# Input and first norm in one block, the even mixer's low parts moved ahead, the last expert's result by output halves

### What is the reference?

```python
def rms_norm(x, g):
    y = x * lax.rsqrt(jnp.mean(x * x, axis=-1, keepdims=True) + EPS)
    return y * g

# layer 0
h = h + even_mixer(rms_norm(h, e_norm1_g), ...)   # h @ w_in (3608 columns), then mLSTM (4 heads) and
                                                  # gated linear attention (4 heads), then @ w_out
h = h + swiglu(rms_norm(h, e_norm2_g), ...)       # d_ff 3584
# layer 1
h = h + odd_mixer(rms_norm(h, o_norm1_g), ...)    # retention and RWKV-7
h = h + moe_swiglu(rms_norm(h, o_norm2_g), ...)   # top 2 of 8 experts, d_ff 3584
return rms_norm(h, final_norm_g)

def even_mixer(h, ...):
    p = h @ w_in
    ml_qk, ml_v, ml_o, ml_if, g_q, g_k, g_v, g_r, g_low = split_cols(p, E_SPLITS)
    ml_qk = silu(causal_depthwise_conv(ml_qk, ml_conv_w, ml_conv_b))     # 4 taps
    ...                                            # ml_if (8 columns) and g_low (16 columns) are the narrow part
```

### What was edited?

`embed` now also computes the first norm, with the squares taken in four pairs as the copies come and summed by eight matmuls; the norm's own block is gone. The order of the first loads is another, and some move into the even mixer's block; where TensorE and not the whole program needs them, TensorE waits for them. In the even mixer VectorE's `lo()` calls move: the taps of each half are cut in two calls, one `lo()` stands between those of the first half, one of the two ahead of those of the second half is gone, one comes ahead of the products with the scores and one fewer behind the normalised rows. In the last expert the final four down pieces are multiplied mostly by output halves, its copies, differences, scatter and squares go by halves, the gain is multiplied in before the root is known, and the last scaling is done for one half of the tokens on ScalarE and for the other on VectorE.

```diff
@@ -233,30 +233,38 @@
 def embed(k):
 
     nc, g = k.nc, k.g
-    loaded, rest_loaded, turned, kept = k.sem("x_loaded"), k.sem("rest_loaded"), k.sem("x_turned"), k.sem("x_kept")
-    zeroed = k.sem("narrow_zeroed")
+    loaded, params_loaded, turned, kept = k.sem("x_loaded"), k.sem("params_loaded"), k.sem("x_turned"), k.sem("x_kept")
+    zeroed, squared, summed, rooted = k.sem("narrow_zeroed"), k.sem("norm1_squared"), k.sem("norm1_summed"), k.sem("norm1_rooted")
+    k.narrow_loaded, k.rest_loaded = k.sem("narrow_loaded"), k.sem("rest_loaded")
     with ExitStack() as own:
         x = k.sb("x_rows", [P, TH, D], own)
+        sq = k.h
         block = own.enter_context(nc.Block())
 
         @block.sync
         def _(sp):
             sp.dma_start(k.consts[:, 0:2 * P], g.consts[:, 0:2 * P]).then_inc(loaded, 16)
             sp.dma_start(x[:, :, :], g.x[0].rearrange("(a p) d -> p a d", p=P)).then_inc(loaded, 16)
-            sp.dma_start(k.params[:, :], g.params).then_inc(rest_loaded, 16)
-            sp.dma_start(k.consts[:, 2 * P:], g.consts[:, 2 * P:]).then_inc(rest_loaded, 16)
-            sp.dma_start(k.even_consts[:, :], g.even_consts).then_inc(rest_loaded, 16)
+            sp.dma_start(k.params[:, :], g.params).then_inc(params_loaded, 16)
+            k.load_chunks(sp, 1)
             w = g.e_w_in[0]
             sp.wait_ge(zeroed, 1)
             for at, c0, n in ((0, 2048, 4), (32, 2052, 4), (64, 3592, 16)):
-                sp.dma_start(k.narrow[:, :, at:at + n], w[:, c0:c0 + n].rearrange("(k p) c -> p k c", p=P)).then_inc(rest_loaded, 16)
-            sp.dma_start(k.gate_up[:, :], g.e_gla_gate_up[0]).then_inc(rest_loaded, 16)
-            sp.dma_start(k.router[:, :, :], g.o_moe_router[0].rearrange("(k p) e -> p k e", p=P)).then_inc(rest_loaded, 16)
-            k.load_chunks(sp, SLOTS)
+                sp.dma_start(k.narrow[:, :, at:at + n], w[:, c0:c0 + n].rearrange("(k p) c -> p k c", p=P)).then_inc(k.narrow_loaded, 16)
+            sp.dma_start(k.gate_up[:, :], g.e_gla_gate_up[0]).then_inc(k.narrow_loaded, 16)
 
         @block.scalar
         def _(act):
             act.preload_act_table_set(LN_EXP)
+            for i in range(4):
+                act.wait_ge(kept, 2 * i + 2)
+                act.activation(sq[:, 2 * i:2 * i + 2, :], k.res[:, 2 * i:2 * i + 2, :], ACT.Square).then_inc(squared, 1)
+            act.wait_ge(params_loaded, 16)
+            act.wait_ge(summed, 1)
+            act.activation(k.rstd[:, :], k.bank(0)[:, 0:T], ACT.Ln, bias=k.p("eps"), scale=1.0 / D).then_inc(rooted, 1)
+            act.wait_ge(rooted, 1)
+            act.activation(k.rstd[:, :], k.rstd[:, :], ACT.Exp, scale=-0.5).then_inc(rooted, 1)
+            act.wait_ge(rooted, 2)
 
         @block.gpsimd
         def _(pool):
@@ -269,6 +277,10 @@
                 for a in range(TH):
                     ins = pe.transpose(k.bank(kt)[:, a * P:(a + 1) * P], x[:, a, kt * P:(kt + 1) * P], k.c("ident"))
                 ins.then_inc(turned, 1)
+            for kt in range(KT):
+                pe.wait_ge(squared, kt // 2 + 1)
+                ins = pe.matmul(k.bank(0)[:, 0:T], k.c("ones"), sq[:, kt, :], start=kt == 0, stop=kt == KT - 1)
+            ins.then_inc(summed, 1)
 
         @block.vector
         def _(dve):
@@ -276,47 +288,6 @@
                 dve.wait_ge(turned, kt + 1)
                 dve.tensor_copy(k.res[:, kt, :], k.bank(kt)[:, 0:T]).then_inc(kept, 1)
             dve.wait_ge(kept, KT)
-            dve.wait_ge(rest_loaded, 16 * 8)
-
-
-def rms_norm(k, name, end, after=None):
-
-    nc = k.nc
-    squared, summed = k.sem(name + "_squared"), k.sem(name + "_summed")
-    rooted, folded = k.sem(name + "_rooted"), k.sem(name + "_folded")
-    with ExitStack() as own:
-        sq = k.sb(name + "_sq", [P, KT, T], own)
-        block = own.enter_context(nc.Block())
-
-        @block.sync
-        def _(sp):
-            k.load_chunks(sp, end)
-            if after:
-                after(sp)
-
-        @block.scalar
-        def _(act):
-            act.activation(sq[:, 0:4, :], k.res[:, 0:4, :], ACT.Square).then_inc(squared, 1)
-
-            act.wait_ge(summed, 1)
-            act.activation(k.rstd[:, :], k.bank(0)[:, 0:T], ACT.Ln, bias=k.p("eps"), scale=1.0 / D).then_inc(rooted, 1)
-            act.wait_ge(rooted, 1)
-            act.activation(k.rstd[:, :], k.rstd[:, :], ACT.Exp, scale=-0.5).then_inc(rooted, 1)
-            act.wait_ge(rooted, 2)
-
-        @block.tensor
-        def _(pe):
-            pe.wait_ge(folded, 4)
-            pe.matmul(k.bank(0)[:, 0:T], k.c("ones"), sq[:, 0, :], start=True, stop=True).then_inc(summed, 1)
-
-        @block.vector
-        def _(dve):
-
-            dve.tensor_tensor(sq[:, 4:8, :], k.res[:, 4:8, :], k.res[:, 4:8, :], ALU.mult).then_inc(folded, 1)
-            dve.wait_ge(squared, 1)
-            for i, n in enumerate((4, 2, 1)):
-                dve.wait_ge(folded, i + 1)
-                dve.tensor_tensor(sq[:, 0:n, :], sq[:, 0:n, :], sq[:, n:2 * n, :], ALU.add).then_inc(folded, 1)
 
 
@@ -507,6 +478,11 @@
 
         @block.sync
         def _(sp):
+            k.load_chunks(sp, 2)
+            sp.dma_start(k.even_consts[:, :], k.g.even_consts).then_inc(k.rest_loaded, 16)
+            sp.dma_start(k.consts[:, 2 * P:], k.g.consts[:, 2 * P:]).then_inc(k.rest_loaded, 16)
+            k.load_chunks(sp, SLOTS)
+            sp.dma_start(k.router[:, :, :], k.g.o_moe_router[0].rearrange("(k p) e -> p k e", p=P)).then_inc(k.rest_loaded, 16)
             k.load_chunks(sp, E_OUT + SLOTS)
 
         @block.gpsimd
@@ -576,6 +552,7 @@
                         ins = pe.transpose(k.bank(bank + h // 2)[:, at:at + P], src[:, a, h, :], k.c("ident"))
                 ins.then_inc(sem, 1)
 
+            pe.wait_ge(k.narrow_loaded, 16 * 4)
             for kt in range(KT):
                 pe.wait_ge(x.normalised, kt + 1)
                 ins = pe.matmul(k.bank(SMALL)[0:80, 0:T], k.narrow[:, kt, :], k.h[:, kt, :], start=kt == 0, stop=kt == KT - 1)
@@ -586,6 +563,7 @@
                 ins = pe.matmul(k.bank(LOW)[:, i * T:(i + 1) * T], k.gate_up[:, i * P:(i + 1) * P], low[:, :], start=True, stop=True)
             ins.then_inc(s.low_done, 1)
             pieces(5)
+            pe.wait_ge(k.rest_loaded, 16 * 3)
             pe.wait_ge(s.rows_ready, 2)
             for i, row in enumerate((U, MAX_M)):
                 for a in range(TH):
@@ -800,8 +778,8 @@
                 dve.tensor_tensor(half(c, 0), half(c, 0), half(gqk[:, 2:4, :], 0), ALU.mult)
                 dve.tensor_tensor(half(c, 1), half(c, 1), half(gqk[:, 0:2, :], 1), ALU.mult).then_inc(s.cross_ready, 1)
 
-            def taps(n):
-                for i in range(4):
+            def taps(n, first):
+                for i in (first, first + 1):
                     ch = (n - 1) * 4 + i
                     dve.wait_ge(s.tap_done, ch + 2 - i % 2)
                     for d in (1, 2, 3):
@@ -809,7 +787,8 @@
                                                        in1=qk[:, ch, d:], op0=ALU.mult, op1=ALU.add)
                         if d < 3 or i < 3:
                             step(ins)
-                ins.then_inc(s.conv_done, 1)
+                if first:
+                    ins.then_inc(s.conv_done, 1)
 
             kept = [0]
 
@@ -896,7 +875,9 @@
                 dve.scalar_tensor_tensor(out=wts[:, h, T:T + P], in0=b[:, P:T], scalar=cols[:, 0, 1, h:h + 1], in1=k.c("future")[:, 0:P],
                                          op0=ALU.subtract, op1=ALU.max).then_inc(s.limited, 1)
             lo()
-            taps(1)
+            taps(1, 0)
+            lo()
+            taps(1, 2)
             lo()
             dve.wait_ge(s.gqk_kept, 2)
             crosses(0)
@@ -904,8 +885,9 @@
             lo()
             crosses(2)
             crosses(3)
-            lo(2)
-            taps(2)
+            lo(1)
+            taps(2, 0)
+            taps(2, 2)
             lo()
             for i in (4, 5, 6, 7):
                 crosses(i)
@@ -950,7 +933,7 @@
                 for a in range(TH):
                     dve.tensor_scalar(xr[:, a, h, :], xr[:, a, h, :], mean_var[:, a, h, 0:1], rstd[:, a, h:h + 1], ALU.subtract,
                                       ALU.mult).then_inc(s.x_normal, 1)
-            lo(4)
+            lo(3)
             dve.wait_ge(s.gla_rooted, 1)
             for h in range(4):
                 for a in range(TH):
@@ -2414,7 +2397,30 @@
             ins = pe.matmul(k.bank(1)[:, 0:1], x.hot_now[:, a, i, :].bitcast(F32), x.now[:, a, 1, i:i + 1], start=a == 0, stop=a == 1)
         ins.then_inc(x.weighed, 1)
 
-    def expert(e, i, gathers):
+    def last_down(e):
+
+        def split(f):
+            pe.wait_ge(k.lo_ready, PIECES * x0 + PIECES - MF + f + 1 + PIECES * e)
+
+        def part(f, n):
+            hid, slot, cols = slice(f * CAP, (f + 1) * CAP), (PIECES - MF + f) % X_SPLIT, slice(n * CH, (n + 1) * CH)
```

(62 more changed lines are left out.)

### What does the profiler show before the change?

One profiled execution on the slowest core, in us unless ns is written; L12 is line 12 of the kernel. 1 busy time (PEld: TensorE's weight loads), 2 busy tenths in 40 slices (PEclk: granted clock), 3 DMA queues, 4 the chain that ended last, 5 costly groups with the idle time before them and its releaser, 6 DMA issues.

```text
span 1618.3 us, 25927 instructions
## 1 busy us (share of the span) xinstructions
PE 1564.6 (97%) x10470; PEld 1369.8 (85%) x10470; DVE 1288.7 (80%) x1405; ACT 1064.2 (66%) x1230; POOL 23.6 (1%) x32
## 2 busy tenths in 40 slices
PE   5989999999999999999999999999999999999997
PEld 4869999999899898888888888888888888888886
DVE  5975755555785466999998999998999998999996
ACT  3635544444743236777878787788787788787786
POOL 0000000000003000000000000000000000000000
PEclk8999999999999998999999999999999999999999
DMA  6423554554533109999999999999999999999980
GB/s 213 157 105 106 207 198 169 207 170 169 201 106 106 54 2 343 394 395 392 394 393 354 360 371 370 362 359 346 361 360 380 360 362 349 357 369 373 349 300 28
DMA packets 193079, 443.07 MB, mean 274 GB/s; under 512 B 10416, under 2 KB 11712, under 8 KB 192960
## 3 DMA queue, kind: packets, MB, share of 16 engines
q1 hardware_dynamic: 192960, 441.40, 75.1%
HBM read 440.32 MB, written 1.05 MB: 273 GB/s over the span
## 4 chain that ended last, share of the span: by engine, by line
PE 61%; DVE 0%; ACT 0%; issue 0%; DVEq 0%
PE ps L2235 19%; PE ps L2237 19%; PE ps L2236 19%; PE ps L2451 2%; PE ps L2405 1%; PE ps L2499 1%; PE ps L2131 0%; PE ps L2126 0%; PE ps L2148 0%; PE ps L2414 0%; PE ps L2539 0%; ACT moe_tok_hi L2263 0%; PE ps L2461 0%; DVE ps L2170 0%; DVE res L2528 0%
## 5 line engine op out<-in xcount | busy, mean ns | idle before, releaser
L2229 DVE TENSOR_TENSOR moe_w_lo<-ring_more,moe_w_hi 128x1024 fp32r<-128x1024 f32 x336 | 402.1, 1223 | 42.6 <-ACT moe_w_hi L2223 39.2
L2223 ACT CAST moe_w_hi<-ring_more 128x1024 fp32r<-128x1024 f32 x336 | 348.5, 1051 | 68.0 <-PE ps L2237 67.0
L2229 DVE TENSOR_TENSOR moe_w_lo<-ring,moe_w_hi 128x1024 fp32r<-128x1024 f32 x288 | 346.9, 1223 | 40.0 <-ACT moe_w_hi L2223 36.0
L2235 PE MATMUL ps<-moe_w_hi,moe_tok_hi 128*128 128x512 f32 x896 | 354.4, 396 | 0.7 <-ACT moe_tok_lo L2263 0.7
L2237 PE MATMUL ps<-moe_w_lo,moe_tok_hi 128*128 128x512 f32 x896 | 349.5, 390 | 0.0
L2236 PE MATMUL ps<-moe_w_hi,moe_tok_lo 128*128 128x512 f32 x896 | 348.7, 389 | 0.0
L2223 ACT CAST moe_w_hi<-ring 128x1024 fp32r<-128x1024 f32 x288 | 299.9, 1051 | 63.8 <-PE ps L2237 63.4
L371 DVE TENSOR_TENSOR d_w_lo<-ring,d_w_hi 128x1024 fp32r<-128x1024 f32 (+1 forms) x160 | 192.7, 1211 | 113.4 <-ACT d_w_hi L366 112.8
L366 ACT CAST d_w_hi<-ring 128x1024 fp32r<-128x1024 f32 (+1 forms) x160 | 165.0, 1036 | 177.5 <-PE ps L424 174.0
L422 PE MATMUL ps<-d_h_hi,d_w_hi 128*128 128x256 f32 x912 | 262.4, 288 | 11.8 <-DVE d_w_lo L371 6.8
L423 PE MATMUL ps<-d_h_lo,d_w_hi 128*128 128x256 f32 x912 | 258.6, 284 | 0.0
(11 more groups left out here) (382 smaller groups left out, 1713.2 us busy)
## 6 DMA issues: line engine op xcount, KB each, us to landing
ring<-in_o_moe_w_gate_dram SPq DMA_DIRECT2D x64, 1024.0 KB, 7.1
ring_more<-in_o_moe_w_down_dram SPq DMA_DIRECT2D x64, 1024.0 KB, 6.6
ring_more<-in_o_moe_w_up_dram SPq DMA_DIRECT2D x56, 1024.0 KB, 6.7
ring<-in_o_moe_w_up_dram SPq DMA_DIRECT2D x48, 1024.0 KB, 7.2
ring_more<-in_o_moe_w_gate_dram SPq DMA_DIRECT2D x48, 1024.0 KB, 7.0
ring<-in_o_moe_w_down_dram SPq DMA_DIRECT2D x32, 1024.0 KB, 5.9
res<-in_o_moe_w_down_dram SPq DMA_DIRECT2D x16, 1024.0 KB, 6.6
ring<-in_e_w_in_dram SPq DMA_DIRECT2D x7, 2048.0 KB, 8.5
```

Source lines behind the costliest of these rows:

```text
L2223: act.copy(x.w_hi[:, j % X_SPLIT, :], expert_slot(k, j // 2)[:, j % 2 * PIECE:(j % 2 + 1) * PIECE]).then_inc(x.hi_ready, 1)
L2229: dve.tensor_tensor(x.w_lo[:, j % X_SPLIT, :], expert_slot(k, j // 2)[:, j % 2 * PIECE:(j % 2 + 1) * PIECE], x.w_hi[:, j % X_SPLIT, :].bit ...
L2235: pe.matmul(out, x_hi, hi, start=start, stop=False)
```

### What were the times without the change?

| stretch of the profiled execution | TensorE busy us | VectorE busy us | granted clock | DMA GB/s |
|---|---|---|---|---|
| 0 to 10 us | 3.47 | 2.73 | 1.00 | 225 |
| 10 to 20 us | 0.80 | 4.14 | 0.66 | 320 |
| 20 to 30 us | 6.95 | 7.89 | 0.65 | 315 |
| 60 to 80 us | 17.75 | 19.29 | 1.00 | 155 |
| 80 to 100 us | 18.83 | 18.56 | 1.00 | 107 |
| 100 to 140 us | 33.64 | 23.32 | 0.91 | 106 |
| 1600 to 1610 us | 8.52 | 4.69 | 1.00 | 7 |
| 1610 to 1618.3 us | 0.06 | 2.48 | 0.75 | 126 |

### Did it help?

Faster: a run takes 0.79% less time than it did.

The kernel after takes 1609.91 us (median of 4 runs, 1606.71 to 1610.39) against 1623.61 us (median of 4, 1621.4 to 1625.13) before: ratio 0.9921, 95% interval 0.9907 to 0.9935, so 11 to 15 us faster. The profiled execution took 1606.71 us, with a span of 1604.9 us; 1618.3 before.

A forecast was written before the change was run, and what follows sets the result against it. TensorE was taken as the limit almost everywhere, so earlier work for it counts: 6 + 3 + 2.7 = 11.7 us won, giving 1611 us, with 1606 to 1616.5 us for 8 times in 10.

The forecast's parts named there:

- the three mechanisms: Whole kernel: TensorE gets work earlier by 6 us at first, 3 us in the even mixer, about 2.7 us after the last product.
- the start: Input and first norm: normalising begins near 15 us, first projection matmul near 23 instead of 29.34; 6 us won.
- the middle: Even mixer, 110 to 120 us: moved low parts give TensorE work it lacks; 3 us, as VectorE is nearly full 60 to 100.
- the end: After the last down product: earlier half 0 copy, gain ahead of the root, one scaling per engine side by side; about 2.7 us.
- the joined block: Input and first norm in one block: sums end near 14 us, normalising begins near 15.
- the narrow weights: First loads: queued behind a 2 MB chunk, may land at 17 to 18 us, stopping first small matmuls but not the normalising.
- the order of the loads: Strongest way to slower: narrow loads land near 30 us behind the 2 MB chunk, small matmuls start 7 us later, about 1627 us.
- a wait for all small loads: Before the change, named with a block boundary and squares with three folds as lying between input and first projection; no separate size.
- the row that the forecast quoted: Profile from 110 to 120 us before the change: TensorE busy 5.58 of 10 us at a mean clock of 0.78.
- the scalings: Last expert: two scalings took 2.48 us; one is left on each engine, side by side.
- early half: Last expert: half 0 has its copy 1.4 us before the down products end.
- four half squares: Last expert: they cost about as much as two whole squares of 1.02 us each in a row.

### Why was the prediction right, and where its terms were not?

The forecast was 1611 us, in a range of 1606 to 1616.5 us, as 11.7 us won: 6 at the start, 3 in the middle, 2.7 at the end. Measured were 1609.91 us and 13.7 us between the medians. The direction and two of the three mechanisms held; one term was nearly exact, one too small and one almost absent. That the time came within 1.1 us of the forecast is in part luck: the middle won 2.2 us more than its term and the end 2.4 us less, and 1.5 us came from code that nobody touched.

**The main cause.** TensorE gets its first projection work 6.6 us sooner and later in the even mixer loses 5.2 us less to waiting and to its own slow clock. Together that is 11.8 us late in the mixer. With the start alone changed the kernel took 1616.07 us, 0.9964 of before, and was 4.7 us ahead late in the mixer; with start and end changed but the low parts in the old order it took 1615.97 us and was 5.1 us ahead there. So of the 11.8 us the moved low parts hold 5.2, counted from the start's 6.6; against the two kernels without them, whose lead of 5.6 and 6.3 us shrank by about 1 us on the way, they hold 6.1 to 6.4.

**The start, 6 us forecast, 6.58 measured.** The normalising was to begin near 15 us and began at 15.38; the first projection matmul was expected near 23 and ran at 22.76. The forecast gave the gain to the joined block and feared the narrow weights, which now queue behind the 2 MB chunk, until 17 or 18 us. They did not hold anything up: the first small matmul ran at 16.01 us, 0.63 us behind the start of the first normalised tile, and waited for that tile. These loads had landed by 13.7 us. And the order of the loads, taken for a risk, is almost half of the gain: with the old order and the joined block kept, ScalarE waited for the first chunk until 18.38 us and the first projection matmul ran at 25.79, 3.0 us later. The forecast also read the delay of before as a wait for all small loads. The last of these landed at 11.8 us; the block then stood until 15.4 us, as SyncE was issuing three chunks of 2 MB until 15.05.

**The middle, 3 us forecast, 5.2 measured.** The forecast took one figure for TensorE's missing low parts and put none on its clock. The waits of TensorE between 100 and 120 us, in the kernel before:

```profile
106.34 0.47 PE L422 MATMUL ps<-d_w_hi,d_h_hi 128*128 128x512 f32 x1 [1.95 <-DVE d_w_lo L371]
116.42 0.80 PE L422 MATMUL ps<-d_w_hi,d_h_hi 128*128 128x512 f32 x1 [4.42 <-DVE d_w_lo L371]
```

and in the kernel after:

```profile
107.68 0.50 PE L393 MATMUL ps<-d_w_hi,d_h_hi 128*128 128x512 f32 x1 [1.69 <-DVE d_w_lo L342]
111.97 0.50 PE L393 MATMUL ps<-d_w_hi,d_h_hi 128*128 128x512 f32 x1 [1.28 <-DVE d_w_lo L342]
115.69 1.09 PE L552 MATMUL ps<-consts,h 128*128 128x128 f32 x8 [0.68 <-DVE h L934]
```

Before they are 6.4 us together, after 3.7 (the last for a normalised row). That is 2.7 us, near the forecast. (An earlier wait at the taps, 2.25 us, is cut to 0.61, but VectorE is full there and waits of 1.28 and 0.90 us follow: a lead of 8.25 us behind it is back at 6.58 us by the output gate.) The rest is the clock. The kernel before, in stretches of 2 us (TensorE busy first, granted clock third from the end):

```profile
112.00:114.00 2.00, 0.00 (x0) 0.00 (x0) 1.79 (x9) 0.00 (x0) 0.00 (x0) 1.00 0.00 0
114.00:116.00 2.00, 0.00 (x0) 0.00 (x0) 2.00 (x6) 0.00 (x0) 0.00 (x0) 0.91 0.02 4
116.00:118.00 2.00, 1.58 (x4) 1.31 (x5) 1.83 (x7) 0.00 (x0) 0.00 (x0) 0.50 0.00 0
118.00:120.00 2.00, 2.00 (x7) 1.54 (x6) 1.90 (x12) 0.39 (x2) 0.00 (x0) 0.50 0.00 0
120.00:122.00 2.00, 2.00 (x6) 1.63 (x5) 2.00 (x4) 0.13 (x2) 0.00 (x0) 0.50 0.00 0
```

TensorE stands idle from 112 to 116 us, its clock falls to 0.50 (1.2 of 2.4 GHz), and 5.6 us of matmuls from 116 to 122 us run at half speed, which would be 2.8 us of work at the full clock. In the kernel after the clock is 1.00 from 94 to 122 us. The whole mixer gives the same split: from the copy of the first projection's result to the root of the gated attention TensorE was idle for 10.85 us before and 8.10 after, and busy for 83.04 and 80.59 us with the same matmuls, so 2.7 us are waits and 2.5 us clock. The mean clock of 0.78 was in the row that the forecast quoted, but it got no term of its own. The Trainium skill has this in "Advanced Engine Details and Errata", section "Clock Domains": on trn2 the clock of the array is gated to 1.2 GHz when idle. The trace agrees, with 0.50 behind 4.42 us without a matmul and 1.00 where that wait is gone; it also shows the clock still at 0.50 for 6 us of matmuls behind the wait. Most of the 5.2 us belongs to the low part ahead of the scores: with the one between the taps put back the mixer still won 4.4 us.

**The end, 2.7 us forecast, 0.3 measured.** This term failed. From the last down product to the end of the span it was 11.80 us before and is 11.54 after; the two kernels with the old end have 11.80 and 12.05 us, the five with the new end and the branch 11.33 to 11.85, so the gain is 0.3 to 0.4 us, and the new order of the last products takes 0.2 us of it back (8.36 us instead of 8.16). By stage:

| from the last product's end, us | before | after | won |
|---|---|---|---|
| to the first square | 3.37 | 2.57 | 0.80 |
| from there to the root | 2.15 | 2.78 | -0.63 |
| from there to the end of the last scaling | 3.11 | 1.81 | 1.30 |
| from there to the end of the span | 3.17 | 4.38 | -1.21 |

The forecast was right on the scalings. Its early half was held up, its four half squares were to cost about as much as two whole ones and take 0.6 us longer with the sum of the halves behind them, and it had nothing on the stores.

First, the forecast let half 0 flow on as soon as its copy was there. But TensorE passes a branch between the last product and the scatter, a load of a register and a jump past the second pass. It was there in the kernel before as well:

```profile
1607.98 2.08 PE L2539 MATMUL ps<-moe_tok_hi,moe_scatter_now 128*128 128x512 f32 x8 [1.48 <-ACT moe_tok_hi L2509]
```

The profile puts this wait of 1.48 us down to the copy, but the first half's copy had ended at 1607.12 us, and 0.86 us of the wait came behind it. After, the half's high part is ready at 1592.85 us and the scatter starts at 1594.97, 1.61 us behind the product. With the branch left out of TensorE's program alone the gap was gone, the first square came 1.00 us after the product instead of 2.57, and the end 10.02 us instead of 11.54. An earlier half gains only what is not hidden under this gap. What the old end would gain without the branch was not run. The Trainium skill says in "Runtime: NRT & Kernel Launch", section "Instruction fetch mechanics", that a taken branch whose target is outside the fetched window waits for its instructions to be fetched. The trace agrees so far that a fetch of instructions (queue 8) starts 1.1 us ahead of the last product's end in the kernel after and is absent in the kernel without the branch; load, branch and fetch together cost 1.5 us of the end, and no run parts them.

Second, the stores. Before, the store of the first half of the tokens was issued at 1613.96 us, while the second half was still being scaled (until 1615.13). After, both stores wait for both scalings. Stretches of 1 us of the kernel after (the last two columns are DMA share and GB/s):

```profile
1601.00:1602.00 1.00, 0.00 (x0) 0.00 (x0) 0.00 (x0) 0.00 (x0) 0.00 (x0) 0.68 0.62 250
1602.00:1603.00 1.00, 0.00 (x0) 0.00 (x0) 0.00 (x0) 0.00 (x0) 0.00 (x0) 0.50 1.00 401
1603.00:1604.00 1.00, 0.00 (x0) 0.00 (x0) 0.00 (x0) 0.00 (x0) 0.00 (x0) 0.50 1.00 393
```

and of the kernel before:

```profile
1614.00:1615.00 1.00, 0.00 (x0) 0.00 (x0) 1.00 (x1) 0.00 (x0) 0.00 (x0) 0.55 0.18 70
1615.00:1616.00 1.00, 0.00 (x0) 0.00 (x0) 0.13 (x1) 0.00 (x0) 0.00 (x0) 0.50 1.04 418
```

The last scaling ends at 1600.52 us after and at 1615.13 before, 7.16 and 8.63 us behind the last product: here 1.47 us are won. From there to the end it is 4.38 us after and 3.17 before: 1.21 us are given back. The 1 MB moves at about 400 GB/s in both, 2.6 us in all. The first bytes move some 0.85 us behind the first issue in both: before, at about 1614.8 us, that delay and the first 0.3 us of the transfer were over when the second scaling ended; after, at about 1601.4 us, the delay and the whole transfer come behind the last scaling. This is read from the two traces; no kernel with the new scalings and staggered stores was run.

**A term that the forecast lacked.** From the end of the mixer to the last expert the profiled execution won another 1.5 us in code that is the same before and after. A second profiled execution of the same kernel won 2.7 us there, and other variants anything from a loss of 4.4 us to a gain of 2.6. The traces show the clock behind it: between 150 and 1590 us it was at half for 20.5 us in the kernel before, for 17.1 and 13.7 us in the two executions of the kernel after, and for 27.3 us where 4.4 us were lost (between 570 and 574 us its mean is 0.57 in one execution of the kernel after and 1.00 in the other). The runs of one kernel, which spread by 1.6 to 5.6 us, go the same way: the kernel after took 1606.71 us at a mean granted clock of 0.993 and 1610.24 and 1610.39 us at 0.989. Whether the change has a part in it is open.

### What carries over to other kernels?

Price an idle gap of TensorE twice, once as the gap and once as the half-speed matmuls behind it: here 2.7 us of closed waits brought another 2.5 us through the clock. When a short wait ahead of a long VectorE chain can take one more piece of preparation (here 1.2 us of low part in a wait of 1.8 us), TensorE has work for most of the chain. And before splitting the last work of an engine in halves, look in the trace for what lies between the two stages on that engine whatever the data do, such as a branch, and ask whether a store that used to start early now waits for everything (here 1.2 us, by the traces).

### What did the runs show of the hardware?

- Where TensorE passes a conditional block that is not entered, it stood idle for 1.37 to 1.85 us between two matmuls in all seven profiled executions, and not at all once the block was gone; ScalarE, which keeps its own, shows 2.16 to 2.36 us before its next instruction at the same place.
- With the same bytes, the order of the first loads was worth 3.0 us of the start: the chunk needed first landed behind everything else, and ScalarE took it up at 18.38 us instead of 15.34.
- Issuing three loads of 2 MB in a row behind the small ones kept SyncE busy for 5.20 us, and the block that held them could not end before that; one such load, issued fourth, took 0.43 us.
- The same wait of 2.25 us at the taps left the clock at 1.00 in the kernel before and went with a mean of 0.83 in three kernels whose start was 5.5 to 6.3 us sooner. How long TensorE waits does not alone decide whether its clock falls.
